# Scale row of the first norm by products with ones, first weight chunk in a gate and a value part, and four kinds of steps in other slots

**Profile.** The page is one execution under the profiler, slowest core; times in us unless marked ns, Lnnn a source line. Parts: engine busy times, 40 slices in busy tenths (PEclk is TensorE's granted clock), DMA queues, the critical chain, the costliest instruction groups (busy, mean ns, idle before and its releaser), DMA issues.

```text
span 707.7 us, 9877 instructions
## 1 busy us (share of the span) xinstructions
PE 692.0 (98%) x3430; PEld 555.7 (79%) x3430; DVE 550.7 (78%) x866; ACT 374.6 (53%) x571; POOL 140.1 (20%) x126
## 2 busy tenths in 40 slices
PE   4999999999999999999999999999999999999998
PEld 4776888777777787888798888888888888888886
DVE  4468989988999967677768687786666775997995
ACT  6254555887888766544464434334344333654660
POOL 2000477944665304232300000000000000000000
PEclk9999999999999999999999999999999999999999
DMA  8731314112121252212416568856678647864442
GB/s 247 227 125 61 119 59 120 61 61 64 56 70 52 66 202 90 89 61 61 129 68 192 173 182 252 242 177 180 191 218 252 204 159 285 290 220 153 158 165 90
DMA packets 88443, 103.85 MB, mean 147 GB/s; under 512 B 6859, under 2 KB 67631, under 8 KB 88407
## 3 DMA queue, kind: packets, MB, share of 16 engines
q1 hardware_dynamic: 88263, 102.86, 46.3%
q10 hardware_dynamic: 144, 0.52, 0.3%
HBM read 86.84 MB, written 16.54 MB: 146 GB/s over the span
## 4 chain that ended last, share of the span: by engine, by line
PE 92%; DVE 2%; ACT 2%; POOL 2%; issue 1%; DMA 1%; ACTq 0%; POOLq 0%; DVEq 0%
PE bank L1799 79%; PE bank L1805 4%; PE bank L1819 2%; PE bank L1985 2%; PE bank L2009 2%; POOL u_acc L868 1%; PE bank L1960 1%; ACT w_hi L944 1%; DVE w_lo L648 1%; DMA x_in<-in_x 1%; PE bank L1981 1%; PE bank L2075 1%; POOL stats L848 0%; PE bank L2084 0%; PE bank L2092 0%
## 5 line engine op out<-in xcount | busy, mean ns | idle before, releaser
L1799 PE MATMUL bank<-h_hi,w_hi 128*128 128x512 f32 (+1 forms) x528 | 206.1, 390 | 0.0
L1799 PE MATMUL bank<-h_hi,w_lo 128*128 128x512 f32 (+1 forms) x528 | 202.5, 384 | 0.0
L1799 PE MATMUL bank<-h_lo,w_hi 128*128 128x512 f32 (+1 forms) x528 | 202.4, 383 | 0.0
L1799 PEld LDWEIGHTS bank<-h_hi,w_hi 128*128 128x128 f32 x528 | 99.3, 188 | 20.7 <-issue 2.3
L1799 PEld LDWEIGHTS bank<-h_hi,w_lo 128*128 128x128 f32 x528 | 99.2, 188 | 20.0
L1799 PEld LDWEIGHTS bank<-h_lo,w_hi 128*128 128x128 f32 x528 | 99.4, 188 | 18.4
L1653 DVE SCALAR_TENSOR_TENSOR f<-bank,prm,f 128x511 f32<-128x511 f32 x88 | 65.8, 748 | 60.8 <-ACT f L1199 55.3
L868 POOL TENSOR_TENSOR u_acc<-tapped,u_acc 128x511 f32<-128x511 f32 (+29 forms) x60 | 89.3, 1488 | 42.8 <-ACT tapped L1144 39.5
L1199 ACT ACTIVATE f<-bank,prm 128x512 f32<-128x512 f32 x44 | 34.2, 777 | 70.5 <-PE bank L1799 70.3
L648 DVE TENSOR_TENSOR w_lo<-w_raw,w_hi 128x2048 fp32r<-128x2048 f32 x24 | 55.2, 2301 | 6.5 <-ACT w_hi L944 6.4
L630 DVE SCALAR_TENSOR_TENSOR u_acc<-u_in,prm,u_acc 128x511 f32<-128x511 f32 (+29 forms) x60 | 53.7, 906 | 0.9
(11 more groups left out here) (280 smaller groups left out, 1197.4 us busy)
## 6 DMA issues: line engine op xcount, KB each, us to landing
w_raw<-in_w_up SPq DMA_DIRECT2D x44, 512.0 KB, 6.1
w_raw<-in_w_in SPq DMA_DIRECT2D x34, 512.0 KB, 4.6
down_raw<-in_w_down SPq DMA_DIRECT2D x22, 512.0 KB, 5.4
weight_sums<-down_raw SPq DMA_DIRECT2D x11, 768.0 KB, 5.3
w_raw<-in_w_out SPq DMA_DIRECT2D x12, 512.0 KB, 4.5
weight_sums<-w_sum SPq DMA_DIRECT2D x11, 512.0 KB, 2.7
w_raw<-weight_sums SPq DMA_DIRECT2D x6, 768.0 KB, 6.0
down_raw<-weight_sums SPq DMA_DIRECT2D x5, 768.0 KB, 4.4
```

Of the source, the lines that this page charges most:

```text
L1799: ins = pe.matmul(o, a, b, start=first and i == 0 and q == 0, stop=last and i == n - 1 and q == 2)
```

**Timings so far.**

- median of 3: 709.6 us (709.12 to 709.63)
- the profiled execution: 709.37 us, span 707.7 us
- TensorE matmul busy: 692.0 us, 98% of the span
- VectorE busy: 550.7 us, 78%
- ScalarE busy: 374.6 us, 53%
- GpSimd busy: 140.1 us, 20%
- chain that ended last: PE 92%, DVE 2%, ACT 2%, POOL 2%, issue 1%, DMA 1%
- granted TensorE clock: full in all 40 slices

**Computes.**

```python
def rms_norm(x, g):
    xf = x.astype(jnp.float32)
    y = xf * lax.rsqrt(jnp.mean(xf * xf, axis=-1, keepdims=True) + EPS)
    return (y * g.astype(jnp.float32)).astype(x.dtype)
...
def sparse_attention(q, k, v, iq, ik, iw, rel_bias):
...
        score = jnp.einsum("bqsh,bqh->bqs", jax.nn.relu(dots), iwb) * (N_IDX_HEADS ** -0.5)
        causal = s_pos[None, :] <= t_pos[:, None]
        score = jnp.where(causal[None], score.astype(jnp.float32), -jnp.inf)
        _, idx = lax.top_k(score, topk)
...
def reference(x, rel_bias, norm_mix_g, w_in, conv_dw_w, conv_dw_b, conv_ln_g, conv_ln_b,
              q_norm_g, k_norm_g, ssm_conv_w, ssm_conv_b, dt_bias, a_log, d_skip, ssm_norm_g,
              w_out, norm_ffn_g, w_up, ffn_conv_w, ffn_conv_b, w_down):
    bsz, s_len, _ = x.shape
    for i in range(DEPTH):
        h = rms_norm(x, norm_mix_g[i])
        proj = h @ w_in[i]
        ca, cg, q, k, v, iq, ik, iw, z, xbc, dt = jnp.split(proj, SPLITS, axis=-1)

        u = ca * jax.nn.sigmoid(cg)
        u = causal_dwconv(u, conv_dw_w[i], conv_dw_b[i])
        u = jax.nn.silu(layer_norm(u, conv_ln_g[i], conv_ln_b[i]))
...
        att = sparse_attention(qh, kh, vh,
                               iq.reshape(bsz, s_len, N_IDX_HEADS, IDX_DIM), ik, iw, rel_bias)
...
        y = ssd_scan(xs_h, dtf, a,
                     bm.reshape(bsz, s_len, SSM_GROUPS, SSM_STATE),
                     cm.reshape(bsz, s_len, SSM_GROUPS, SSM_STATE))
        y = (y + d_skip[i].astype(jnp.float32)[:, None] * xs_h.astype(jnp.float32)).astype(x.dtype)
        y = rms_norm(y.reshape(bsz, s_len, SSM_INNER) * jax.nn.silu(z), ssm_norm_g[i])

        x = x + jnp.concatenate([u, att, y], axis=-1) @ w_out[i]

        h = rms_norm(x, norm_ffn_g[i])
        f = causal_dwconv(h @ w_up[i], ffn_conv_w[i], ffn_conv_b[i])
        fa, fg = jnp.split(f, 2, axis=-1)
        x = x + (jax.nn.silu(fg) * fa) @ w_down[i]
    return x
```

**Modification.** Seven things change. The scale row of the first norm is loaded as one line of 4 KB instead of as a copy for each of 128 partitions; two products with a row of ones spread it over the partitions, and VectorE copies it out of the accumulator. The ones are made first on GpSimd, and TensorE runs 4 and then 10 products of ones by ones around the spreading, whose results are not used. The first chunk's loads are a gate part, and a value part in two pieces; ScalarE makes the high part of the gate half, VectorE that of the value half. The products of the first chunk follow in gate and value parts, and its second pass in two halves of 256 columns. Four selection steps of blocks 2 and 3 leave slots 33 to 35 for slots 38 to 42. The conv norm's way back (`lnT`) and its low parts (`clo`) each move by one slot. The low part of the last of the chunks in slots moves by one slot.

```diff
@@ -77,8 +77,8 @@
 FILL = {6: "aa", 7: "aaa", 8: "aaa", 10: "1121", 11: "1212", 12: "31213", 14: "2131", 
         15: "21321", 16: "23112", 18: "31", 19: "23", 20: "121", 22: "31213", 23: "21a3", 
         24: "21123a1", 25: "2", 26: "3", 27: "12", 28: "13", 30: "a213", 31: "12a13", 
-        32: "21321a", 33: "123", 34: "123", 35: "a121", 36: "32a3", 38: "232a", 39: "3223a", 
-        40: "2323", 42: "a232", 43: "a33a3", 44: "3a3a", 46: "3d3", 47: "d", 48: "addd", 
+        32: "21321a", 33: "1", 34: "12", 35: "a11", 36: "32a3", 38: "2323a", 39: "32232a", 
+        40: "23233", 42: "a2322", 43: "a33a3", 44: "3a3a", 46: "3d3", 47: "d", 48: "addd", 
         50: "add", 51: "a", 52: "ddda", 54: "ddd", 55: "a", 56: "ddda", 58: "ddd", 59: "ad", 
         60: "dadd", 62: "dadd", 63: "dddd", 64: "d"}
 POOL_SLOTS = {1: {15: 1, 16: 2, 21: 2, 22: 1, 23: 2, 24: 2, 29: 2, 30: 2, 31: 1, 32: 2, 33: 2,
@@ -86,11 +86,12 @@
               2: {43: 1, 44: 2, 45: 1, 46: 2, 47: 2, 48: 1, 49: 2, 50: 1, 51: 2, 52: 2, 53: 1,
                   54: 2, 55: 1, 56: 2, 57: 2, 58: 1, 59: 2, 60: 2, 61: 1, 62: 1}}
 LN_SLOTS = (66, 66, 67, 67)
-LNT_SLOTS = (69, 69, 70, 70)
-CLO_SLOTS = (70, 70, 71, 71)
+LNT_SLOTS = (70, 70, 71, 71)
+CLO_SLOTS = (71, 71, 72, 72)
 LATE_LO = CHUNKS.index(("out", ("att", 1)))
 SSD_SLOTS = (68, 72, 76, 80)
 DW_POOL = (1, 2)
+WARM = (4, 10)
 
 
 POOL_COLS = 640
@@ -135,7 +136,7 @@
     for c in range(1, UP0 + 1):
 
         fill[4 * c - 4].append(("hi", c))
-        fill[4 * c - (2 if c == LATE_LO else 3 if c < UP0 else 4)].append(("lo", c))
+        fill[4 * c - (2 if c == LATE_LO else 3)].append(("lo", c))
 
     streams = {str(b): iter([(k, b, r) for r in range(TOPK // 8) for k in ("topmax", "topmark")]
                             + [("sel", b)]) for b in (1, 2, 3)}
@@ -373,6 +374,7 @@
 
 DRAINS = [(len(ACC) + 3 - b) // 4 for b in range(4)]
 DRAINS += [sum(RING[g][2] == b for g in AUX) for b in (4, 5, 6)] + [len(OUT)]
+GM_BANKS = [RING["hT", NT - 1, 0][2], RING["hT", NT - 2, 1][2]]
 
 
 def build(nc, x, rel_bias, norm_mix_g, w_in, conv_dw_w, conv_dw_b, conv_ln_g, conv_ln_b, q_norm_g,
@@ -429,6 +431,7 @@
         xn = at("x_normed", [P, NT, DM], F32, r6)
         rows = at("param_rows", [P, 4, P], F32, rs)
         gm_row = at("gm_row", [P, DM], F32, r3)
+        gm_line = at("gm_line", [1, DM], F32, r3 + 4 * DM)
         ws_raw = at("small_raw", [P, KD, ID + 12], F32, r4)
         ws_hi = at("small_hi", [P, KD, ID + 12], F32R, r4 + 4608)
         ws_lo = at("small_lo", [P, KD, ID + 12], F32R, r4 + 9216)
@@ -547,6 +550,8 @@
                              "gm_row_landed", "gf_row_landed"))
         w_landed = [sem(f"w_landed{n}") for n in range(NSLOT)]
         w_hi_ready, w_lo_ready = sem("w_hi_ready"), sem("w_lo_ready")
+        gate_landed, value_hi_ready = sem("first_gate_landed"), sem("first_value_hi_ready")
+        ones_made, gm_spread, gm_row_ready = sem("ones_made"), sem("gm_spread"), sem("gm_row_ready")
         pool_lo_ready = sem("pool_lo_ready")
         ws_hi_ready, ws_lo_ready = sem("ws_hi_ready"), sem("ws_lo_ready")
         acc_step, aux_done, out_done = sem("acc_step"), sem("aux_done"), sem("out_done")
@@ -639,6 +644,9 @@
         def width(p):
             return 2048 if p < NP2 else 1536
 
+        def first_part(w, s):
+            return w[:, 0, :].rearrange("p (k s n) -> p k s n", k=KD, s=2)[:, :, s]
+
         def part_lo(eng, c, ready):
 
             cols = slice(0, POOL_COLS) if ready is pool_lo_ready else \
@@ -666,6 +674,14 @@
                     dst = slot.rearrange("p (k n) -> p k n", k=KD)
                     for a in (0, 4):
                         sp.dma_start(dst[:, a:a + 4], src[:, a:a + 4]).then_inc(done, 16)
+                elif c == 0:
+
+                    dst = slot.rearrange("p (k s n) -> p k s n", k=KD, s=2)
+                    src = w_in[:, C_CG:C_CG + P].rearrange("(k p) n -> p k n", p=P)
+                    sp.dma_start(dst[:, :, 0], src).then_inc(gate_landed, 16)
+                    src = w_in[:, C_CA:C_CA + P].rearrange("(k p) n -> p k n", p=P)
+                    for a in (0, 4):
+                        sp.dma_start(dst[:, a:a + 4, 1], src[:, a:a + 4]).then_inc(done, 16)
                 elif what in ("conv", "up"):
                     w, ca, cg = (w_in, C_CA, C_CG) if what == "conv" else (w_up, 0, D_FF)
                     dst = slot.rearrange("p (k s n) -> p k s n", k=KD, s=2)
@@ -829,11 +845,12 @@
                 ins.then_inc(pool_step, 1)
                 pool.wait_ge(pool_step, n_link[0])
 
+            link(pool.memset(ones[:, :], 1.0))
+            pool.sem_inc(ones_made, 1)
             link(pool.memset(ident[:, :], 0.0))
             link(pool.affine_select(out=ident[:, :], in_=ident[:, :], compare_op=ALU.not_equal,
                                     fill=1.0, base=0, pattern=[[-1, P]], channel_multiplier=1))
             link(pool.memset(half_neg, -0.5))
-            link(pool.memset(ones[:, :], 1.0))
             link(pool.affine_select(out=tri[:, :], in_=ones[:, :], compare_op=ALU.is_ge, fill=0.0,
                                     base=0, pattern=[[1, P]], channel_multiplier=-1))
             link(pool.memset(neg_l[:, :], 0.0))
@@ -944,7 +961,7 @@
                 act.activation(whi[:, c % NSLOT, :], wraw[:, c % NSLOT, :], ACT.Copy)\
                     .then_inc(w_hi_ready, 1)
 
-            act.dma_start(gm_row[:, :], norm_mix_g.to_broadcast([P, DM])).then_inc(s_gm, 16)
+            act.dma_start(gm_line[:, :], norm_mix_g).then_inc(s_gm, 16)
 
             act.wait_ge(s_const, 1)
             act.activation(warm[:, 0:1], half_neg[:, 0:1], ACT.Square)
@@ -1012,7 +1029,12 @@
                     act.wait_ge(dtu_ready, 1)
                     act.activation(dtl, dtu, ACT.Ln).then_inc(dtl_ready, 1)
                 elif k == "hi":
-                    split_hi(s[1])
+                    if s[1] == 0:
+                        act.wait_ge(gate_landed, 16)
+                        act.activation(first_part(whi, 0), first_part(wraw, 0), ACT.Copy)\
+                            .then_inc(w_hi_ready, 1)
+                    else:
+                        split_hi(s[1])
                 elif k == "idx":
                     _, b, h = s
                     i = (b - 1) * NIH + h
@@ -1276,6 +1298,11 @@
                                             .rearrange("p (k q) -> p k q", k=4),
                                             hhi[c].bitcast(F32), ALU.subtract), key, t, g)
 
+            for g in range(2):
+                dve.wait_ge(gm_spread, g + 1)
+                dve.tensor_copy(gm_row[:, 512 * g:512 * g + 512], bank[GM_BANKS[g]][:, :])\
+                    .then_inc(gm_row_ready, 1)
+
             for s in PLAN:
                 k = s[0]
                 if k == "sqx":
@@ -1286,11 +1313,15 @@
                 elif k == "norm":
                     t = s[1]
                     if t == 0:
-                        dve.wait_ge(s_gm, 16)
+                        dve.wait_ge(gm_row_ready, 2)
                     dve.wait_ge(rstd_ready, t + 1)
                     dve.scalar_tensor_tensor(out=xn[:, t, :], in0=x_sb[:, t, :],
                                              scalar=rstd[:, t:t + 1], in1=gm_row[:, :],
                                              op0=ALU.mult, op1=ALU.mult).then_inc(xn_ready, 1)
+                elif s == ("hi", 0):
+
+                    dve.wait_ge(w_landed[0], 32)
+                    dve.tensor_copy(first_part(whi, 1), first_part(wraw, 1)).then_inc(value_hi_ready, 1)
                 elif k == "hTlo":
                     norm_lo("hT", s[1])
                 elif k == "wsplit":
@@ -1339,6 +1370,8 @@
                         in1=aneg.unsqueeze(1).to_broadcast([P, NT, SH]), op0=ALU.mult,
                         op1=ALU.mult).then_inc(dta_ready, 1)
                 elif k == "lo":
+                    if s[1] == 0:
+                        dve.wait_ge(value_hi_ready, 1)
                     part_lo(dve, s[1], w_lo_ready)
                 elif k == "glu":
                     j = s[1]
@@ -1811,10 +1844,10 @@
                 return product(o, [(h[:, kk, v], l[:, kk, v], hhi[:, kk, f], hlo[:, kk, f])
                                    for kk in ks], first=ks[0] == 0, last=ks[-1] == KD - 1)
 
-            def first_pass(w, h, first, last, f=slice(0, SEQ)):
+            def first_pass(w, h, first, last, f=slice(0, SEQ), parts=(0, 1)):
 
                 w = w[:, 0, :].rearrange("p (k s n) -> p k s n", k=KD, s=2)
-                for v in range(2):
+                for v in parts:
                     for kk in range(KD):
                         ins = pe.matmul(ps("cg" if v == 0 else "ca", 0)[:, f], w[:, kk, v], h[:, kk, f],
                                         start=first and kk == 0, stop=last and kk == KD - 1)
@@ -1836,6 +1869,20 @@
                 k = s[0]
                 if k == "norm":
                     if s[1] == 0:
+                        def idle_product():
```

(30 more changed lines are left out.)

**Estimate beforehand.** TensorE, busy 98% of the span, was taken as the bound, so time is won only where it stands still or works ahead of its first real product. 1.6 - 0.3 + 0.9 + 0.8 = 3.0 us won: 706.6 us, range 704.6 to 708.8.

**Outcome.** About level: a run takes 0.16% more time than it did.

The changed kernel takes 710.11 us (median of 14 runs, 710.02 to 711.78) against 709.41 us before (median of 14, 709.11 to 709.73): 0.70 us more. The ratio is 1.0016, interval 1.0009 to 1.0023. The ratio lies above that of the medians (1.0010) because 4 of the 14 runs took 711.7 to 711.8 us at a mean granted clock of 0.997 to 0.998; all others took 710.0 to 710.2 us at 0.999 or 1.000. So the change made the kernel slightly slower, by 0.1% by the medians and 0.16% by the ratio, and not 3 us faster.

What follows compares the result with a forecast made beforehand.

Steps and rivals of the forecast that it cites:

- start, both its terms: Kernel start: 1.6 us won by the one-line scale row and split weights, 0.3 us lost on the halved second pass.
- selection steps out of three slots: Before the first selection mask: moving four selection steps removes TensorE's 0.9 us wait on VectorE's logit step.
- conv norm's way back one slot later: At the state-space scores: moving the conv norm's transposes one slot frees TensorE's 0.8 us wait.
- low part beside the second norm: At the second norm: moving it one slot counts as nothing, as it may crowd VectorE as much as relieve it.
- a way to a slower time: Crowded VectorE, new waits of 1 to 2 us each, head start lost: 711 us; slower by over 0.2% given 0.08.
- first step: Kernel start: scale row loaded as one line, spread by products, ready before the first norm product; start wins 1.6 us.
- Second step: Kernel start: without the 128-fold scale-row copy, 0.52 MB, x lands 1.3 to 1.9 us sooner.
- Third step: Kernel start: first weight split in halves on two engines no longer ends after the last transposes; within the 1.6 us.
- Fourth step: First chunk's second pass: 32 products of 256 columns instead of 16 of 512 lose 0.3 us.
- Fifth step: Before the first selection mask: four selection steps moved remove TensorE's 0.9 us wait, also if TensorE comes earlier.
- Sixth step: State-space scores: conv norm's transposes moved one slot should free TensorE's last wait, 0.8 us.
- Seventh step: Second norm: low part moved one slot counted as nothing, crowding VectorE perhaps as much as relieving it.

**Why the prediction was wrong.**

**The outcome.** The forecast was 706.6 us, 3.0 us won; the kernel took 710.11 us against 709.41 us. The main cause is the start, where a gain of 1.3 us was forecast and 0.86 us was lost: with the new start alone the kernel took 710.27 us against 709.51 us. The slot moves (selection steps, the conv norm's way back and one low part, each in other slots of the plan), forecast at 1.7 us won, won nothing that can be told: with them alone it took 709.32 us against 709.51 us, interval of the ratio 0.9988 to 1.0006.

| term (minus is faster) | forecast, us | measured by the traces, us |
|---|---|---|
| start, both its terms | -1.3 | +0.86 (0.22 up to the last norm product, 0.53 from there to the first weight product, 0.11 behind it) |
| selection steps out of three slots | -0.9 | -1.11 |
| conv norm's way back one slot later | -0.8 | +0.55 (won 1.0, lost 1.6) |
| low part beside the second norm | 0 | +0.39 |
| sum | -3.0 | +0.69 |

The forecast also told a way to a slower time, 711 us: a crowded VectorE that can't follow, with new waits on the moved selection steps and on the moved low part. The time came near that, but not that way: the selection steps won 1.11 us, and the low part cost 0.39 us.

**The start, first step that failed: with the scale row loaded as one line and spread over the partitions by TensorE, the row would be ready before the first norm product needs it, and the start would win 1.6 us.** Instead the first weight product came 0.75 us later, at 16.77 us and not at 16.02. x did come sooner: ScalarE began on its first tile at 4.05 us and not at 6.10. But the spreading took its place as the last thing to arrive. Two products of 512 columns in float32 run from 3.1 to 6.9 us, and two copies of 0.69 us follow, which end at 7.6 us. VectorE works through its steps in order, and the copies stood ahead of the first tile's mean square, which so waited until 7.53 us for a row that it does not use. With the copies behind the mean square, and the rest of the change in place, the first weight product came 0.68 us sooner and the kernel took 709.37 us, against 709.32 us for the kernel before beside it. Even then the first norm product waited for the second copy, at 7.75 us. Whether the row loaded as before would have done better with the rest of the change was not run. The forecast counted the bytes saved, and did not set the time of the replacement beside the time of what it replaced.

**Second step, mis-sized and in part untested: x would land 1.3 to 1.9 us sooner, and the whole start with it.** ScalarE began on the four tiles 2.05, 1.64, 1.01 and 0.96 us sooner, so the last tile won less than was forecast. What this was worth was hidden by the scale row. Between the first norm product and the last lie four rounds of VectorE and GpSimd: mean square, root, product. They took 5.0 us with the change and without it, from 8.43 to 13.43 us after and from 8.19 to 13.21 us before, and with VectorE's copies moved they took 5.0 us again, all 0.68 us sooner. So the first norm product sets the others, and in the changed kernel it waited for the row and not for x. The fourth root alone took 1.52 us against 0.55 us for the first, in both kernels, beside a VectorE product of 1.27 us.

**Third step that failed: with the high part of the first weights split between two engines, nothing else would hold the first weight product.** The split itself came true: ScalarE's gate half ends at 14.85 us where the whole ended at 15.97, ahead of the last transposes. The forecast went no further, to the next thing that the first product needs: the two accumulators into which it writes still hold the first tile's transposed values, and VectorE's low parts are what empties them. The change put the value half's copy, 0.68 us, ahead of these. With that copy behind the first two low parts, the transposes started where they did and the first weight product came 0.60 us sooner; the kernel took 709.59 us, against 709.51 us for the kernel before beside it. In all six runs with the new start the first weight product starts 1.54 us after the first low part: 15.23 and 16.77 us in the whole change, 14.63 and 16.17 with the copy moved, 14.75 and 16.29 without the products of ones, 14.55 and 16.09 with the copies of the row moved. It is the same step that paces them all.

**Fourth step: 0.3 us lost on the second pass in halves.** Right in kind and near in size: 32 products of 256 columns and then the gate table take 3.93 us from start to start (20.67 to 24.60), 16 of 512 took 3.74 us (20.00 to 23.74), so 0.19 us more. The first pass, now in gate and value parts, took 0.08 us less (3.90 against 3.98 us), so both together lost 0.11 us.

**The products of ones by ones.** The forecast gave them no term. Behind them the transposes of a tile start 0.11 us apart from the first one on (11.20 us). Before, they started 0.21 us apart until 14.6 us, and 0.11 us apart from there on. The granted clock of the rows reads 1.00 in both kernels and doesn't show this change of pace. The Trainium skill (TensorE: Matmul & The Clock Gate, What's actually happening) names two levels of TensorE's clock, 1.2 GHz after idleness and 2.4 GHz when busy; the halved spacing agrees. The faster transposes won nothing, since the last tile's norm product ends at 14.7 us whatever the pace of the earlier ones. Leaving all fourteen out brought the first weight product 0.48 us forward, because the first four stood ahead of the spreading; the kernel took 709.77 us, against 709.51 us for the kernel before beside it.

**Fifth step: four selection steps out of three slots would free TensorE's wait of 0.9 us.** Right: that wait on VectorE near 140 us was gone, and the distance to the kernel before moved by 1.11 us between 130 and 142 us, with a delayed start as well as with the old one (1.1 us there). With the other two slot moves undone, that gain, less the 0.86 us of the start, reached the end: 0.25 us ahead at 142 us, 0.26 us at the last low part.

**Sixth step that failed: moving the conv norm's transposes frees TensorE's wait of 0.8 us.** The wait went, 1.0 us was won at 275 us, and 1.6 us was lost at 292 us. The transposes also feed ScalarE. One slot later they left it idle for 3.59 us and then made it work almost without a gap from 279.7 to 292.1 us, up to the decay on which TensorE then waited 0.8 and 0.3 us. The decay ended at 292.12 us, 0.39 us later than before, although TensorE had come 1.27 us sooner. The forecast looked at who waited, and not at what the moved step starts on another engine. With this move and the next undone the kernel took 709.13 us, against 709.32 us for the kernel before beside it; the whole change took 710.11 us, against 709.41 us.

**Seventh step that failed: the low part moved by one slot beside the second norm counts as nothing, as it crowds VectorE as much as it relieves it.** It cost 0.39 us, and by GpSimd, of which the forecast did not speak. VectorE was indeed relieved, and the root for the second tile of the second norm could start 1.29 us sooner. But VectorE subtracts two operands of 128x2048 for 2.28 us, now beside that root on GpSimd, which took 2.53 us and not 0.55 us and so ended 0.69 us later; TensorE's wait for the second norm grew from 0.9 to 1.2 us. The Trainium skill (SBUF — State Buffer, Who interferes with whom) says that a VectorE instruction with two inputs in SBUF contends with a GpSimd instruction that reads SBUF; the trace agrees, with 2.53 us against 0.55 us. With the low part one slot earlier all four roots took 0.55 us.

**What stays open.** In part of the runs the kernel took 1.2 to 1.7 us more at a mean granted clock of 0.997 to 0.998: 4 of 14 runs of the whole change, 5 of 11 without the products of ones, 1 of 11 with the copies of the row moved, and none of 11 with the start alone, with the slot moves alone, with the value half moved or with the two slot moves undone. No profile caught such a run, so neither where the clock fell nor what brings it is known; the products of ones are not needed for it. Nor were the three repairs of the start (the copies behind the mean square, the value half behind the low parts, no products ahead of the spreading) run together, so whether the new start can win anything is not shown.

**What to carry to other kernels.**

When a change replaces a slow load by work of engines, put the finish time of the new work beside that of the slowest thing it was waiting with, and look at where the new steps stand in the queues of the in-order engines: here VectorE's copies of the row ahead of a step that doesn't need them cost 0.68 us, and the value half's copy ahead of the low parts 0.60 us, while tiles of x that came 1.0 to 2.0 us sooner brought nothing to the first weight product. Before moving a step because its neighbour waits, follow what the step feeds on the other engines until the next place where the critical engine meets them. Here, with the critical engine 98% busy, a gain or a loss reached the end to within a tenth of a microsecond wherever no such meeting place lay behind it, so the distance between two traces, read instruction by instruction, shows where each part of the outcome arises.

**What the runs showed of the hardware.**

A GpSimd operation on a 128x1 column took 0.55 us with VectorE idle, 1.52 us beside a VectorE product of two 128x1024 operands (1.27 us) and 2.53 us beside a VectorE difference of two 128x2048 operands (2.28 us): it ended 0.4 us after VectorE in each of the two cases (13.39 against 12.98 us; 351.55 against 351.14 us). In both it had started 0.16 us after VectorE. The third root of the first norm, which started within 0.1 us of a like VectorE product (10.38 and 10.45 us after, 10.25 and 10.21 us before), took 0.55 us. A float32 product with a single row of 128 ones and 512 columns took 1.9 us of TensorE at the start of the kernel (3.78 us for two; without the products of ones ahead 3.75 us). That was at the slower of the two paces seen, at which the records of the products of ones before and behind it start 0.21 us apart; at the faster one it was not measured.
